# Expert stage of a decoder trunk: two weight units ahead of the down products, down products by column half

## What was changed

TensorE computes units 0 and 1 of block 1 before the down product of block 0, and units 2 and 3 after it. Every down product now goes by column half, and within it by piece, so a piece counts as used in the second half only. `GATE_UP_USED` and `DOWN_USED` hold the new place of each unit and piece in the count of `unit_used`, for u = 0 and u = 1. The order of the loads is as before.

```diff
@@ -2123,6 +2123,7 @@
     pieces = [(t, slice(0, D)) for t in range(TT - 1)] + [
         (TT - 1, slice(0, D // 2)), (TT - 1, slice(D // 2, 3 * D // 4)), (TT - 1, slice(3 * D // 4, D))]
     unit_used = sems.sem("ex_unit_used")
+    GATE_UP_USED, DOWN_USED = ((1, 2, 3), (4, 5, 9)), ((6, 7, 8), (10, 11, 12))
     idx_ready, loads_passed, first_x_in, x_in = sems.sem("ex_idx_ready", "ex_loads_passed", "ex_first_x_in", "ex_x_in")
     x_turned, x_ready, product_done, sig_ready, gated, h_done, h_turned, h_ready, down_done, y_read = sems.sem(
         "ex_x_turned", "ex_x_ready", "ex_product_done", "ex_sig_ready", "ex_gated", "ex_h_done", "ex_h_turned",
@@ -2242,11 +2243,16 @@
 
     @block.sync
     def _(sp):
+        def used(b, u, at):
+            wait_apart(sp, loads_passed, unit_used, UNITS * (b - u) + at)
+
         def pair(b, u, e, n):
             if n == PAIRS - 1:
                 wait_apart(sp, loads_passed, product_done, b)
+            elif n > 1:
+                used(b - 1, 1 - u, GATE_UP_USED[1 - u][n] + 2 * UNITS)
             else:
-                wait_apart(sp, loads_passed, unit_used, UNITS * b + (UNITS if n > 1 else 0) + n + 1)
+                used(b, u, GATE_UP_USED[u][n])
             load_pair(sp, io, keep, e, n, u)
 
         def late(b, u, e):
@@ -2256,7 +2262,7 @@
                 if n == DC - 1:
                     wait_apart(sp, loads_passed, down_done, 2 * b)
                 else:
-                    wait_apart(sp, loads_passed, unit_used, UNITS * b + UNITS + PAIRS + n)
+                    used(b - 1, 1 - u, DOWN_USED[1 - u][n] + 2 * UNITS)
                 load_down(sp, io, keep, e, n)
 
         STATIC = N_EXPERTS - 2
@@ -2275,7 +2281,7 @@
                 for n in range(2):
                     pair(i + u, u, e, n)
                 late(i + u, u, e)
-        wait_apart(sp, loads_passed, unit_used, UNITS * n_blocks + 1)
+        wait_apart(sp, loads_passed, unit_used, UNITS * n_blocks + GATE_UP_USED[0][0])
         sp.dma_start(w_final, io["final_norm_w"].rearrange("(a d) -> a d", a=1).to_broadcast([P, D])).then_inc(w_final_in, 16)
         for n, (t, part) in enumerate(pieces):
             sp.wait_ge(finished, n + 1)
@@ -2414,9 +2420,10 @@
         def down(i, u, first):
             b = i + u
             pe.wait_ge(h_ready, b + 1)
-            for n in range(DC):
-                wait_apart(pe, keep["pe_waits"], down_in[n], 16 * b + 16)
-                for c in range(2):
+            for c in range(2):
+                for n in range(DC):
+                    if c == 0:
+                        wait_apart(pe, keep["pe_waits"], down_in[n], 16 * b + 16)
                     if n == 0:
                         pe.wait_ge(y_read, 4 * b + 2 * c + 2)
                         if u == 0 and not first:
@@ -2429,8 +2436,8 @@
                                    start=(n == 0), stop=(n == DC - 1), skip_group_check=True)
                     if n == DC - 1:
                         mm.then_inc(down_done, 1)
-                if n < DC - 1:
-                    mm.then_inc(unit_used, 1)
+                    elif c == 1:
+                        mm.then_inc(unit_used, 1)
 
         def pair(i, first):
             pe.wait_ge(x_ready, 2 * i + (2 if first else 4))
@@ -2447,10 +2454,12 @@
                 spread(3, i, (0, 1))
                 hidden(i)
                 spread(3, i, (2, 3))
-            down(i, 0, first)
             if first:
                 pe.wait_ge(x_ready, 4)
-            for n in range(PAIRS):
+            for n in range(2):
+                gate_up_unit(i, 1, n)
+            down(i, 0, first)
+            for n in range(2, PAIRS):
                 gate_up_unit(i, 1, n)
             if not first:
                 wait_apart(pe, keep["pe_waits"], added, 8 * i + SPREAD)
```

## The computation

```python
def expert_block(args):
    xb, e = args
    return (jax.nn.silu(xb @ w_gate[e]) * (xb @ w_up[e])) @ w_down[e]

ys = lax.map(expert_block, (xs, blk_e)).reshape(n_slots, d)
out = jax.ops.segment_sum(ys * buf_w[:, None], buf_tok, num_segments=n_tok + 1)[:n_tok]
```

## Baseline

| | us |
|---|---|
| median of 3 runs | 2668.78 |
| runs | 2668.69 to 2672.29 |
| the profiled execution's own time | 2672.34 |
| its span | 2670.7 |
| TensorE matmul busy in the span | 2517.0 (94%) |
| VectorE busy | 1135.8 (43%) |
| ScalarE busy | 815.6 (31%) |

### One profiled run, no edit

How to read it: one execution, slowest core, us unless ns; L and a number is a source line. 1 busy time by engine, 2 the same in 40 slices (tenths; PEclk the granted TensorE clock), 3 DMA queues, 4 the chain that set the end, 5 groups by cost and what they waited for, 6 DMA issues and landing times.

```text
span 2670.7 us, 40372 instructions
## 1 busy us (share of the span) xinstructions
PE 2517.0 (94%) x15789; PEld 1695.0 (63%) x15789; DVE 1135.8 (43%) x1648; ACT 815.6 (31%) x1010; POOL 105.6 (4%) x136
## 2 busy tenths in 40 slices
PE   7999999999999999999999998898999989998896
PEld 5888888877787777787788876333333333333342
DVE  5333433344666666666444233332333223323234
ACT  5333444443344445444322222021111111111112
POOL 0000000010000000000000000000000000000000
PEclk9999999999999999999999999899999999999998
DMA  5333333333223232223754534999999999999995
GB/s 169 95 110 110 97 100 93 110 99 93 83 68 88 78 95 80 83 69 92 246 147 141 170 104 187 397 421 421 422 421 422 421 422 422 422 421 422 422 421 218
DMA packets 312384, 594.43 MB, mean 223 GB/s; under 512 B 17098, under 2 KB 238918, under 8 KB 260550
## 3 DMA queue, kind: packets, MB, share of 16 engines
q1 hardware_dynamic: 303372, 559.71, 57.2%
q0 software_dynamic: 8912, 33.22, 3.2%
HBM read 578.02 MB, written 24.64 MB: 226 GB/s over the span
## 4 chain that ended last, share of the span: by engine, by line
PE 75%; DMA 17%; DVE 3%; issue 2%; ACT 1%; SPq 0%; DVEq 0%; ACTq 0%
PE in_z L160 36%; DMA ex_w_up<-in_expert_w_up_dram 17%; PE bank L2399 10%; PE bank L2426 4%; PE bank L2386 1%; PE in_z L150 1%; PE in_z L152 1%; PE mg_z_rw L152 1%; PE mg_z_rw L150 1%; PE in_z L151 1%; PE mg_z_rw L151 1%; DVE in_lo L192 1%; PE rw_b L1315 1%; PE bank L2387 1%; PE in_z L1603 1%
## 5 line engine op out<-in xcount | busy, mean ns | idle before, releaser
L160 PE MATMUL in_z<-xn_hi,in_hi 128*128 128x512 f32 x1440 | 569.4, 395 | 4.7 <-DVE in_lo L192 3.2
L160 PE MATMUL in_z<-xn_hi,in_lo 128*128 128x512 f32 x1440 | 571.7, 397 | 0.0
L160 PE MATMUL in_z<-xn_lo,in_hi 128*128 128x512 f32 x1440 | 564.2, 392 | 0.0
L2399 PE MATMUL bank<-ex_w_gate,ex_xt_sb 128*64 128x512 f32 x768 | 359.3, 617 | 55.9 <-DMA ex_w_up<-in_expert_w_up_dram 55.9
L192 DVE TENSOR_TENSOR in_lo<-in_raw,in_hi 128x2048 fp32r<-128x2048 f32 x122 | 281.6, 2308 | 284.0 <-ACT in_hi L187 167.7
L2401 PE MATMUL bank<-ex_w_up,ex_xt_sb 128*64 128x512 f32 x768 | 360.1, 618 | 0.0
L160 PEld LDWEIGHTS in_z<-xn_hi,in_hi 128*128 128x128 f32 x1440 | 271.1, 188 | 64.9 <-issue 5.3
L160 PEld LDWEIGHTS in_z<-xn_lo,in_hi 128*128 128x128 f32 x1440 | 270.8, 188 | 58.0 <-issue 1.9
L160 PEld LDWEIGHTS in_z<-xn_hi,in_lo 128*128 128x128 f32 x1440 | 271.0, 188 | 55.5
L2399 PEld LDWEIGHTS bank<-ex_w_gate,ex_xt_sb 128*64 128x64 f32 x768 | 104.9, 142 | 278.9 <-issue 278.8
L2426 PE MATMUL bank<-ex_w_down,const 128*64 128x512 f32 x512 | 227.8, 598 | 2.4 <-ACT const L2312 0.6
(11 more groups left out here) (505 smaller groups left out, 3481.9 us busy)
## 6 DMA issues: line engine op xcount, KB each, us to landing
ex_w_down<-in_expert_w_down_dram SPq DMA_DIRECT2D x128, 1024.0 KB, 21.2
ex_w_gate<-in_expert_w_gate_dram SPq DMA_DIRECT2D x96, 1024.0 KB, 23.0
ex_w_up<-in_expert_w_up_dram SPq DMA_DIRECT2D x96, 1024.0 KB, 26.0
in_raw<-in_w_in_dram SPq DMA_DIRECT2D x91, 1024.0 KB, 5.7
in_raw<-in_w_out_dram SPq DMA_DIRECT2D x32, 512.0 KB, 4.7
ex_w_gate0b<-in_expert_w_gate_dram SPq DMA_DIRECT2D x16, 1024.0 KB
ex_w_up0b<-in_expert_w_up_dram SPq DMA_DIRECT2D x16, 1024.0 KB
rt_then_ex_w<-in_expert_w_gate_dram SPq DMA_DIRECT2D x16, 1024.0 KB
```

The lines of the kernel that those rows point to most:

```text
L160: return pe.matmul(out, w[:, k, :], x[:, k, :], start=(n == 0), stop=(n == PASSES * KT - 1), skip_group_check=True)
L2399: pe.matmul(gate_up[low, :], x_t[:, k, halves[u]], w_gate[n][u][:, j, :], start=start, stop=stop, skip_group_check=True)
```

## Expected

The prediction took the DMA engines to bind the expert stage. Its terms, +5 (hole at the start) +1 (last pairs) -1.8 (end), sum to +4.2, forecast as 2673.0 us, within 0.2%; range 2667 to 2678.

## Measured

The kernel now needs 0.51% more time.

| | us |
|---|---|
| before, median of 5 runs | 2672.29 |
| changed, median of 5 runs | 2685.18 (2683.63 to 2686.97) |
| ratio of changed to before | 1.0051, 95% interval 1.0040 to 1.0062 |
| the profiled executions' spans | 2670.7 before, 2685.3 changed |

A forecast was written before the change was run, and what follows sets the result against it.

The forecast's parts named there:

- the DMA engines bind: Expert stage: DMA engines bind, busy share 1.02 at 424 GB/s in a mid-stage stretch, full until the last load lands.
- products moved in mid-stage cost nothing: Steady state of the expert stage: with bytes and load order unchanged, reordered matmuls only move TensorE's waits.
- A hole at the start, never regained: Start of the expert stage: the DMA queue runs dry for some 5 us, never regained; counted as +5.
- the time at which the first down buffer comes free: Start of stage: two units later (6.9 us) and after five eighths of its product, not two (2.6 us): about 1717.
- The moment at which the engines drain: Start of stage: eight loads and one gather, 9 x 2.5 = 22 us from 1689.67, so drained at about 1712.
- An allowance of 1 us for the last pairs: Last pairs, where loads are no longer interleaved: the same delay eats the queue's reserve again; +1 us allowed.
- A gain of 1.8 us at the end: End of stage: ScalarE's read of the first column half hides under matmuls, -1.8 us.
- The rival that was named, another dry stretch in the second pair: Second pair: late release of down buffers drains the queue again, some 5 us, about 2678 us; slower overall got 0.42.

## Looking back

### Why the prediction was right in kind and wrong in size

The main cause: the weight loads bind the expert stage, and the new order of the products frees the shared down buffers later, so that SyncE, which issues loads in one fixed order, stands still on a down load and the DMA engines run dry twice ahead of weights that TensorE then waits for. The holes are 9.3 us at the start of the stage and 7.3 us before the last two pairs, and the kernel takes 12.9 us more (2685.18 against 2672.29 us), where +4.2 us was forecast: 5 for the first hole, 1 for the last pairs, 1.8 off at the end. In the two profiled executions these three measured 10.0, 6.3 and 1.7 us. The steps that failed are the sizes of the first two terms; the mechanism was the right one. Where SyncE issued four loads of units ahead of the blocked down loads at the first hole, and four at the second, with every product left in its new place, the loss fell from 12.9 to 4.6 us. With the units ahead and the down products by piece as before, both holes were there too (5.8 and 2.9 us), and with the column halves alone the time was that of before.

**That the DMA engines bind, and that products moved in mid-stage cost nothing: right.** From the first unit's start to the last wait for weights before the last two pairs, 356.64 MB were moved before and 356.72 MB after the change; the mean rate was 420 GB/s in 849.4 us and 415 GB/s in 859.4 us. The bytes are the same and the time is longer by 10.0 us, about the hole. Outside the holes the rate stayed at some 421 GB/s.

**A hole at the start, never regained: right, but it was put at 5 us and measured 9.3.** The step that failed is the time at which the first down buffer comes free, put at about 1717 us: its load was issued at 1719.87. (The terms that were added, 1708.19 + 6.9 + 2.6, make 1717.7 and a hole of 5.7 us, which was rounded down.) The moment at which the engines drain was right, about 1712. The two units were priced at 3.4 us each, a pace at which TensorE ran just before. Here they took 9.6 us together (1705.53 to 1715.15), in place of 6.9, and they began 0.9 us later than the down product began before (1704.66). Against that, the down product behind them ran at full pace from its start, where before it had begun at half pace, which gave back 1.4 us: in all 2.2 us later than the 1717.7. The timeline of the changed kernel shows the late start and the slow products:

```profile
1705.53 1.08 PE L2405 MATMUL bank<-ex_w_gate0b,ex_xt_sb 128*64 128x512 f32 x1 [1.33 <-DVE ex_xt_sb L2146]
...
1709.82 1.06 PE L2405 MATMUL bank<-ex_w_gate0b,ex_xt_sb 128*64 128x512 f32 x1
...
1711.72 0.59 PE L2405 MATMUL bank<-rt_then_ex_w,ex_xt_sb 128*64 128x512 f32 x1
```

TensorE waited 1.33 us for VectorE's copy of the block's input rows, which the down product used to hide, and then ran at the granted clock of 0.50 (the lower level, 1.2 GHz) until about 1711, with a pair of products, one of gate and one of up, every 0.85 us in place of 0.43. Another 1.5 us or so, an estimate, went from the issue at 1719.87 to the full flow of bytes: in the window from 1720 to 1722 only 115 GB/s were moved, which is 0.55 us of the full rate. The prediction had a term neither for the slow products nor for this.

**An allowance of 1 us for the last pairs: wrong by far, 6.3 us.** The prediction named the place, where loads are no longer interleaved, but put 1 us on it without working out what lies ahead of the blocked load. In mid-loop the units 0 and 1 of the next pair stand between one block's down loads and the next block's units 2 and 3, and after the loop they don't. Four loads (2549.40 to 2555.43) were then all that stood between block 28's down loads and the blocked ones of block 29, which came 16 us later, and the hole was 7.3 us. Block 31's first unit, wanted earlier than before, was late by it: TensorE waited 4.47 us, and the first products after that wait took 1.06 us in place of 0.59, which made the unit 1.6 us longer (5.0 in place of 3.4). With block 30's units loaded ahead of that down load, no such wait was left.

**A gain of 1.8 us at the end: right, 1.7.** From the end of the last down product to the end of the span it was 34.3 us before and 32.6 in each kernel with column halves. But the halves also hold the first pieces of down weights longer. Alone they came out even (2670.32 against 2671.02 us): 1.5 us of hole for 1.7 us of gain. With the units ahead they cost more than they gave: the profiled execution was 14.6 us longer than before with them and 8.1 us without.

**The rival that was named, another dry stretch in the second pair: not seen in the changed kernel,** where TensorE had gone on while the loads stood in the first hole, so that buffers were free early behind it (the next four loads followed at once, from 1723.03 to 1724.60). With the first hole partly filled by loads issued ahead, it did show, with 2.4 us near 1774 us, ahead of the second pair's late down load. In the changed kernel the second dry stretch came in the pairs before the last instead.

The Trainium skill says, on the page "DMA: Bandwidth & Descriptors", section "Anatomy of one DMA — SWDGE (gpsimd) path", that DMA engines do not wait on semaphores: a wait is made on the issuing sequencer, ahead of the dispatch. The trace agrees for these loads, which SyncE issues: 19 us without an issue (1700.55 to 1719.87), though buffers of later loads were free from 1711.7 on.

### What to carry to other kernels

Where transfers bind, a change in the order of the products is priced by when each buffer comes free, and by what the issuing queue has ahead of it at that moment: the reserve in us is, as an estimate, the bytes in flight over the rate. Here it was smallest where the stage starts and where the loop's interleaving of loads ends, and such places have to be worked out apart from the steady state. If the consumer's order is changed, the order of the loads has to follow it, since the first load that can't go holds back all those behind it in its queue. A dry stretch costs time only where something waits behind it: one of 4.5 us ahead of the very last down loads cost nothing here.

### What was not expected of the hardware

TensorE's clock halved in the first pair, and stayed there longer than in the kernel before. The windows of 2 us, before:

```profile
1704.00:1706.00 2.00, 1.43 (x6) 0.59 (x6) 1.45 (x5) 0.39 (x1) 0.13 (x1) 0.50 1.04 434
1706.00:1708.00 2.00, 2.00 (x8) 0.66 (x6) 0.00 (x0) 0.00 (x0) 0.00 (x0) 0.64 0.98 410
1708.00:1710.00 2.00, 2.00 (x12) 0.70 (x10) 0.00 (x0) 0.00 (x0) 0.00 (x0) 1.00 1.03 422
```

and changed:

```profile
1704.00:1706.00 2.00, 0.67 (x6) 0.38 (x5) 1.53 (x6) 0.38 (x1) 0.23 (x1) 0.56 1.00 418
1706.00:1708.00 2.00, 2.00 (x6) 0.54 (x4) 0.00 (x0) 0.00 (x0) 0.00 (x0) 0.50 1.03 430
1708.00:1710.00 2.00, 2.00 (x8) 0.72 (x6) 0.00 (x0) 0.00 (x0) 0.00 (x0) 0.50 1.01 414
```

After an idle time of 0.57 us the full clock was back by 1708, after one of 1.33 us it was back only in the window from 1710 to 1712 (0.74). The two units behind that wait took 2.7 us more than at the full clock (9.6 in place of 6.9), in the one place where a buffer's release was awaited.

It would be wrong to read this as a price that grows with the wait. With the column halves alone TensorE was idle for 0.56 us in the same place, and the clock stayed low about as long as in the changed kernel:

```profile
1702.00:1704.00 2.00, 1.44 (x6) 0.59 (x6) 1.34 (x5) 0.38 (x1) 0.01 (x1) 0.50 1.03 430
1704.00:1706.00 2.00, 2.00 (x6) 0.53 (x4) 0.00 (x0) 0.00 (x0) 0.00 (x0) 0.50 0.97 410
1706.00:1708.00 2.00, 2.00 (x8) 0.70 (x6) 0.00 (x0) 0.00 (x0) 0.00 (x0) 0.50 1.05 434
```

And with the units ahead alone a wait of 2.42 us in mid-stage left it as it was: the products behind it took 0.6 us each, and the granted clock of the windows around it is 1.00.

```profile
2538.92 0.61 PE L2405 MATMUL bank<-ex_w_gate,ex_xt_sb 128*64 128x512 f32 x1 [2.42 <-DMA ex_w_up<-in_expert_w_up_dram]
```

So what the clock adds behind a wait is between nothing and some 2.7 us in these traces, and they give no rule for it.

The Trainium skill states on the page "TensorE: Matmul & The Clock Gate", section "What's actually happening", that the lower clock is the default and that activity releases it. The trace agrees in that the clock rose while TensorE was busy without a break (from 0.50 to 1.00 between 1708 and 1712); why it fell beside 0.56 us of idle time and not beside 2.42 us, no run here shows.
